# Routing in two halves, gathers ahead of scatters, and one block for the experts and the final sum

### What is the reference?

```python
# SEQ 1024, D 1024, 32 experts of width 256 in 4 groups of 8, float32
x = x + merged @ w_out[l]                     # output projection
h = rms_norm(x, norm_ffn_gain[l])
x = x + hier_moe(h, ...)

def hier_moe(h, ...):
    g_prob = softmax(hf @ w_group + b_group)
    g_top, g_idx = top_k(g_prob, 1)           # one group of eight experts
    e_logits = (hf @ w_router + b_router).reshape(t_, N_GROUPS, EXPERTS_PER_GROUP)
    e_top, e_idx = top_k(e_logits[group], 2)  # two experts in it
    e_w = softmax(e_top) * g_top
    for e in range(N_EXPERTS):
        a = silu(hf @ w_gate[e]) * (hf @ w_up[e])
        y = y + gates[:, e:e + 1] * (a @ w_down[e])
```

### Which lines change?

EARLY becomes 4 instead of 5. VectorE prepares its constants at the start of the output projection's block and chooses the first four tiles before it takes up the residual of tile 6. TensorE does the logits of tile 6 ahead of the first count. The row number is multiplied into O instead of R. GpSimd issues the gather of tile t+3 before a scatter, and the scatter is that of tile t-2. The reads of the results, the sum and the stores move into the experts' block; there they wait on a semaphore that GpSimd raises when the last scatter has landed.

```diff
-        EARLY = T - 3
+        EARLY = T // 2
...
+                    logits(T - 2)
                     pe.wait_ge(need_tot, 1)
                     ranks(pe, 0, EARLY).then_inc(r_psum, 1)
-                    logits(T - 2)
                     transposes_h2(T - 1, 1)
                     logits(T - 1)
...
+                    link = Chain(dve, r_dve)
+                    v = nc.vector
+                    dve.wait_ge(r_iota, 2)
+                    link(v.tensor_copy(io[:], iot[:]))
...
                     low_tile(0, 0, 1)
...
                     n = T // 2 - 1
+                    dve.wait_ge(lg_ready, 1 + EARLY)
+                    choose(link, 0, EARLY)
+                    dve.sem_inc(need_tot, 1)
                     tile(n, 0)
                     take_logits(T - 4)
...
                     residual(T - 1, 1, n + 1)
                     take_logits(T - 3)
                     normalise(T - 1, 1, n + 1)
-                    dve.wait_ge(lg_ready, 1 + EARLY)
-                    choose(link, 0, EARLY)
-                    dve.sem_inc(need_tot, 1)
                     take_logits(T - 2)
...
-                        link(v.tensor_tensor(R[:, c, :, :], R[:, c, :, :], last(row1[:, c, :], P), ALU.mult))
...
-                    v.tensor_tensor(O[:], io[:, 0:TILES].unsqueeze(1).unsqueeze(1).broadcast_to([P, 2, T, TILES]),
-                                    last(tile_[:], TILES), ALU.is_equal).then_inc(need_slots, 1)
+                    link(v.tensor_tensor(O[:], io[:, 0:TILES].unsqueeze(1).unsqueeze(1).broadcast_to([P, 2, T, TILES]),
+                                         last(tile_[:], TILES), ALU.is_equal))
+                    v.tensor_tensor(O[:], O[:], last(row1[:], TILES), ALU.mult).then_inc(need_slots, 1)
...
+            def read(eng, c):
+                eng.wait_ge(all_stored, 4)
+                for t in range(T):
+                    eng.dma_start(yc[c][t][:], y_t[t + c * T]).then_inc(yc_in[t][0], 16)
...
                     for t in range(NE):
-                        if t >= 1:
-                            scatter(t - 1)
                         if t + 3 < NE:
                             pool.wait_ge(hgT_psum, t + 1)
                             gather(t + 3)
+                        if t >= 2:
+                            scatter(t - 2)
+                    scatter(NE - 2)
                     scatter(NE - 1)
...
                     over_tiles(pool, over, over_tile)
+                    pool.sem_inc(all_stored, 1)
...
                     over_tiles(act, over, over_tile)
+                    read(act, 0)
```

More of the change, by code:

```diff
@@ L1606, in tile @@
                         normalise(i * 2 + u, u, i + 1)
+                    link = Chain(dve, r_dve)
+                    v = nc.vector
+                    dve.wait_ge(r_iota, 2)
+                    link(v.tensor_copy(io[:], iot[:]))
+                    link(v.tensor_copy(row1[:], row1_i[:]))
+                    link(v.tensor_scalar(rv4[:], io[:, 0:NG], -1.0, float(NG), ALU.mult, ALU.add))
+                    link(v.tensor_scalar(rv8[:], io[:, 0:EPG], -1.0, float(EPG), ALU.mult, ALU.add))
+                    link(v.tensor_scalar(thr[:], io[:, 0:T - 1], 1.0, float(P), ALU.add, ALU.mult))
+                    link(v.tensor_copy(incl[:, 0, :], before[0:NE, 0:NE]))
+                    link(v.tensor_tensor(incl[:, 1, :], before[0:NE, 0:NE], ident[0:NE, 0:NE], ALU.add))
                     low_tile(0, 0, 1)
@@ L1782, in layer_kernel @@
             o_free = sem("o_free")
+            yc = [[at(f"yc{c}{t}", [P, D], F32, 32 + 8 * t + 4 * c) for t in range(T)] for c in range(2)]
+            yc_in = [(s, NE // WR * 32) for s in wgu_in] + [(s, NE // WR * 16) for s in wdn_in]
+            all_stored = hg_clear
+            added = sem("added")
+            out_stored = sem("out_stored")
+            def read(eng, c):
+                eng.wait_ge(all_stored, 4)
+                for t in range(T):
+                    eng.dma_start(yc[c][t][:], y_t[t + c * T]).then_inc(yc_in[t][0], 16)
             def over_experts(eng, step):
@@ L1844, in _ @@
                     over_tiles(sp, over, over_tile)
+                    read(sp, 1)
+                    for t in range(T):
+                        sp.wait_ge(added, t * 2 + 2)
+                        sp.dma_start(out_t[t], x2[:, t, :]).then_inc(out_stored, 16)
+                    sp.wait_ge(out_stored, 16 * T)
                 @block.gpsimd
@@ L2091, in _ @@
                     over_tiles(dve, over, over_tile)
[L2093 to L2110, removed]
                     for t in range(T):
@@ L2120, in _ @@
                                                        op0=ALU.mult, op1=ALU.add).then_inc(added, 1)
[L2122 to L2128, removed]
 def kernel(**inputs):
```

### What did one profiled run look like?

One profiled execution on the slowest core, in us unless ns is written; L12 is line 12 of the kernel. 1 busy time (PEld: TensorE's weight loads), 2 busy tenths in 40 slices (PEclk: granted clock), 3 DMA queues, 4 the chain that ended last, 5 costly groups with the idle time before them and its releaser, 6 DMA issues. The chain is left out here.

```text
span 1415.4 us, 15279 instructions
## 1 busy us (share of the span) xinstructions
PE 1234.8 (87%) x5972; PEld 911.1 (64%) x5972; DVE 725.0 (51%) x1109; ACT 499.8 (35%) x704; POOL 109.5 (8%) x85
## 2 busy tenths in 40 slices
PE   5999999989997898898899998994499999999950
PEld 4888776776774665666566667884366666666630
DVE  4501225565544853594322215335667777776725
ACT  4422145355442533633311105231244445444500
POOL 0000000000000000000000000000112232233210
PEclk9999999999999999899899999996599999999985
DMA  5221400100010112113215204221758898899709
GB/s 196 73 97 52 125 0 31 48 17 31 1 35 26 38 53 67 53 38 97 90 41 183 73 36 164 75 73 37 302 223 339 329 351 340 333 358 362 277 34 356
DMA packets 51916, 192.92 MB, mean 136 GB/s; under 512 B 10225, under 2 KB 14594, under 8 KB 38274
## 3 DMA queue, kind: packets, MB, share of 16 engines
q1 hardware_dynamic: 40322, 166.74, 32.4%
q0 software_dynamic: 9216, 16.80, 3.2%
q10 hardware_dynamic: 2304, 8.39, 1.5%
HBM read 175.11 MB, written 33.55 MB: 147 GB/s over the span
## 5 line engine op out<-in xcount | busy, mean ns | idle before, releaser
L2021 DVE TENSOR_TENSOR wguL<-wgu,wguH 128x2048 fp32r<-128x2048 f32 x64 | 145.8, 2282 | 3.0 <-ACT wguH L1980 3.0
L1980 ACT CAST wguH<-wgu 128x2048 fp32r<-128x2048 f32 x64 | 118.7, 1904 | 20.9 <-PEq L1653 20.9
L171 PE MATMUL ps<-hH,gwH 128*128 128x512 f32 x256 | 112.3, 439 | 10.7 <-ACT gs L201 9.5
L1812 PE MATMUL ps<-wdn,avT 128*128 128x512 f32 x256 | 116.4, 598 | 1.9 <-DVE avT L2032 1.9
L1920 PE MATMUL ps<-wguH,hgH 128*128 128x512 f32 x256 | 113.9, 445 | 4.7 <-DVE hgL L2027 4.7
L171 PE MATMUL ps<-hL,gwH 128*128 128x512 f32 x256 | 103.8, 406 | 0.0
L171 PE MATMUL ps<-hH,gwL 128*128 128x512 f32 x256 | 103.6, 405 | 0.0
L1920 PE MATMUL ps<-wguL,hgH 128*128 128x512 f32 x256 | 101.7, 397 | 0.0
L1920 PE MATMUL ps<-wguH,hgL 128*128 128x512 f32 x256 | 101.5, 397 | 0.0
L1857 POOL DMA_INDIRECT y_rows<-ys,row_id x32 | 68.5, 2141 | 244.3 <-DVE ys L2046 237.5
L1812 PEld LDWEIGHTS ps<-wdn,avT 128*128 128x128 f32 x256 | 46.7, 192 | 48.9 <-issue 46.5
(11 more groups left out here) (304 smaller groups left out, 2401.6 us busy)
## 6 DMA issues: line engine op xcount, KB each, us to landing
wgu<-in_w_gate SPq DMA_DIRECT2D x32, 1024.0 KB, 9.1
wgu<-in_w_up SPq DMA_DIRECT2D x32, 1024.0 KB, 12.6
wdn<-in_w_down SPq DMA_DIRECT2D x32, 1024.0 KB, 7.0
xin<-in_x SPq DMA_DIRECT2D x16, 512.0 KB, 3.6
gw<-in_wd SPq DMA_DIRECT2D x16, 512.0 KB, 3.9
w_raw<-in_wqk SPq DMA_DIRECT2D x6, 1024.0 KB, 5.4
wv_raw<-in_wv SPq DMA_DIRECT2D x2, 2048.0 KB, 8.5
gw<-in_wd SPq DMA_DIRECT2D x16, 256.0 KB, 4.5
```

The source lines that it names most:

```text
L171: mm = pe.matmul(ps[:, bank, :], w[n % 2][:, piece], h[:, k, half * HALF:(half + 1) * HALF], start=(k == 0 and m == 0), stop=(k == KD - 1 ...
L1812: mm = pe.matmul(ps[:, 5 + n, :], avT[u][:, c, :], wdn[w][:, c, n * HALF:(n + 1) * HALF], start=(c == 0), stop=(c == 1))
L1980: nc.scalar.copy(wguH[w % 2][:, :, ks, :], wgu[w][:, :, ks, :]).then_inc(wguH_ready, 1)
L2021: nc.vector.tensor_tensor(wguL[w][:, :, ks, :], wgu[w][:, :, ks, :], wguH[w % 2][:, :, ks, :].bitcast(F32), ALU.subtract).then_inc(wguL_re ...
```

### How long did it take before?

| what | value |
|---|---|
| median of 3 runs | 1413.66 us (1411.42 to 1423.13) |
| profiled execution | 1417.15 us, span 1415.4 us |
| granted TensorE clock, mean | 0.94 |
| PE busy | 1234.8 us (87%) |
| DVE busy | 725.0 us (51%) |
| ACT busy | 499.8 us (35%) |
| DMA, mean | 136 GB/s |

### Did it help?

The changed kernel takes 1394.07 us (median of 4 runs, 1391.18 to 1398.35); the kernel before takes 1418.02 us (median of 4, 1411.42 to 1423.13). The profiled execution took 1394.81 us, its span is 1393.1 us.

The account below looks back on a forecast made before the run. The prediction took the end as one chain of three stages, routing, experts and last reads: 1413.7 - 9 - 13 - 6.5, about 1385 us, range 1377 to 1394.

Parts of the forecast that it names:

- all 13.0 us: Experts: TensorE's waits for gathered rows after the first 8.9 us one all go, with gathers issued some 20 us sooner.
- no new wait: Experts: after taking 13 us off, no other wait appears, though the weight stream comes faster than 339 GB/s.
- the strongest way to the other side: Experts: DMA saturates, weights land late, 11.5 us per expert, plus 29, about 1427 us; slower by over 1% 0.02.
- the order of issue: Experts: the 13.0 us of waits come from gathers issued behind scatters, only one tile ahead of use.
- 9 forecast: Routing: sum of all its terms, minus 9 us.
- little more: Routing: gain beyond about 9 us where tile 6's transposes and logits follow while TensorE is still fast; no separate size.
- two multiplications less, one more and a larger last choice: Routing: two multiplications on R go, one on O comes, minus 1.5 us; last choice of four tiles, plus 1.
- TensorE's wait of 9.08 us for the choice: Routing: TensorE idles until five tiles' counts are chosen; early choice and logits first recover about 9 us.
- The charge for the constants at the start: Projection: seven small constants ahead of the first low tile delay it, plus 1 us.
- The tail: End: results read back sooner after the last scatter lands, in one block, minus 6.5 us; additions and stores unchanged.
- The 2 us set down for the branch and the semaphore: End: some 2 us remain for the branch and the semaphore when the reads share one block.

### Why the prediction missed, and where

The forecast was 1385 us, 28.5 us less than 1413.7 us; measured were 1394.07 us against 1418.02 us, a ratio of 0.9848 (0.9822 to 0.9875). The direction was right, the size was not.

**The main cause of the gain, and of the miss, lies in the experts.** Before, TensorE waited 13.0 us in 12 waits for rows gathered only one tile ahead (and 8.9 us for the first ones). The forecast took all 13.0 us off and said that no new wait would come. The old waits did go: with the old order of gathers and scatters put back into the changed kernel they returned as 12.3 us, and the ratio rose to 0.9896. But the stage from the first gather to the last result shrank by only 9.4 us, from 356.7 to 347.2. The step that failed is "no new wait". The forecast had itself quoted the DMA engines as 0.89 busy at 339 GB/s (1050 to 1200 us), and named late weights as the strongest way to the other side, but only as a whole outcome, at 11.5 us a step and 1427 us; the sum had nothing for them. They came, in a smaller size, 10.25 us a step on average. Between 1160 and 1300 us the engines were 0.94 busy at 357 GB/s, before the change 0.91 at 346; an up-weight load landed 18.2 us after its issue and not 12.7, and ScalarE waited 27.6 us in 20 waits for late weights; part of that reached TensorE. The proof is the changed kernel with half of each later down-weight load left out: TensorE was busy all of the 140 us looked at, a step took 10.02 us, 28 steps (from the first scatter to the 29th) took 280.5 us against 287.0 with all weights, and the ratio fell to 0.9782.

The size can be seen beforehand. A step loads three pieces of 1 MB (3.15 MB) and gathers and scatters some 0.5 MB (16.8 MB in 32 tiles), so by this estimate about 3.7 MB, and a step of 10.0 us asks for about 370 GB/s. The engines moved 354 GB/s from 1044 to 1154 us, while the steps still took 10.0 us. The first eight steps took 80.2 us and the next twenty 206.9, and of ScalarE's 27.6 us of waits only 0.6 us lie before 1130 us. That fits a shortfall that is first met from the weights' four buffers; no run with another number of buffers tested it.

**The waits for rows had two causes, and the forecast named one.** It put them down to the order of issue. The kernel before, with its old order but half of the later down weights, had no such waits either: a gather landed in 7.1 us instead of 9.8, 28 steps took 280.5 us instead of 297.7, and the time was 1398.77 us (ratio 0.9884). Crowded DMA engines made the gather late, and the short lead exposed it. The change hides the gathers' delay and doesn't shorten it (11.0 us to landing in the changed kernel), so the limit shows up one consumer further on. The steps had 17.2 us to win (297.7 - 280.5), the new order won 10.7 of them (297.7 - 287.0), and the late loads keep 6.5. This profile is the best of its kind: three more with the new order and all weights have 288.7 to 290.5 us for the 28 steps, so the order won 7.2 to 10.7 us and the late loads keep 6.5 to 10.0.

**About the limit of the DMA engines.** The traces show 357 GB/s at a busy share of 0.94 in the experts, and 411 GB/s in the final sum, with half-megabyte reads and stores side by side:

```profile
1366.00:1384.00 18.00, 0.00 (x0) 0.00 (x0) 17.61 (x15) 0.00 (x0) 0.00 (x0) 0.50 1.03 411
```

The share reads 1.03 there, so it is good to a few per cent only. The Trainium skill, page "DMA: Bandwidth & Descriptors", section "Where 436 GB/s comes from", says that the memory's side binds transfers between HBM and SBUF at about 358 GB/s for a core. The experts' 357 GB/s agrees with that number, but the 411 GB/s of the last stage doesn't, so the measurement decides: 358 is no ceiling of this core in this run. The same page's section "Measured (HBM→SBUF, 128 partitions, SWDGE, issued from GpSimd)" has 425 GB/s for a single large transfer with the neighbouring core idle, which the 411 is near. Of the two figures the busy share told more of how near the engines were to their limit. Why the experts' mix of weights, gathers and scatters stops at 357 was not tried and stays open.

**The routing came out as summed, but one of its steps was wrong.** From the projection's first cast to the first gather it took 160.8 us before and 152.2 us after: 8.6 us less, against 9 forecast. (The terms that had a size add up to 8.5; the rest stood for the "little more" below.) By the timelines the projection grew by 0.7 us, TensorE's part from the last projection matmul to the last logits shrank by 8.5, and the part from there to the first gather by 0.8, where 0.5 was forecast for two multiplications less, one more and a larger last choice. TensorE's wait of 9.08 us for the choice went, since the choice now ended at 948.1 us, long before TensorE asked. The charge for the constants at the start was set at 1 us; TensorE's wait there grew from 5.55 to 6.22 us. What the forecast had wrong is the second half, that putting the logits of tile 6 first would give a little more while the engine is still fast. In these profiles it cost 3.2 us: with the counts ahead of those logits again and the choice early, this stretch took 148.95 us, and the kernel 1391.68 us (ratio 0.9791, 0.9757 to 0.9826). TensorE then filled its wait for the transposed tile with the counts, at a granted clock of 1.00 (2.4 GHz); in the changed kernel, after a wait of 1.1 us, the mean granted clock of those logits was 0.60, on its way to 0.50 (1.2 GHz), and the same logits took 3.19 us instead of 1.98 (2.93 to 2.96 us in four more profiles with the logits first). Of the 3.2 us, 1.0 is the counts' own time, now inside a wait, and 2.2 the higher clock. The Trainium skill, page "TensorE: Matmul & The Clock Gate", section "What's actually happening", says that the clock has the two levels 1.2 and 2.4 GHz and is set by how busy TensorE has been recently. The trace agrees in the two levels, 0.50 and 1.00; in the changed kernel TensorE was still busy 2.80 of the 3.80 us ahead of the fall, as this row shows:

```profile
960.20:964.00 3.80, 2.80 (x25) 2.53 (x23) 2.19 (x4) 2.29 (x4) 0.00 (x0) 1.00 0.00 0
```

With the choice moved late and the logits left first, the wait came back with 4.43 us and the stretch took 154.97 us: this measures what the early choice is worth with the changed order, 2.8 us, while with the old order it is 160.8 - 149.0 = 11.8 us, the smaller changes of the routing among them. The two edits are alternatives: each takes the logits out from behind the late choice. The kernel with the counts first has one profile, so the 3.2 us rests on it alone.

**The tail was nearly right.** Forecast were 6.5 us, measured 5.8: from the last result's copy to the first read of the results 14.7 us passed before, 8.9 after. With the last block on its own again the gap was 14.4 us and the ratio 0.9895. The 2 us set down for the branch and the semaphore were 3.2 us on GpSimd's sequencer, from the scatter's landing at 1356.64 to the first read at 1359.87.

**The range.** The measured 1394.07 us lies 0.07 us above its upper end. The kernel before was itself 4.4 us slower in the four runs than in the three that the sum started from (1418.02 against 1413.66 us); by the ratio, the changed kernel beside 1413.66 us is 1392.2 us. That the total came so near is partly luck, as two errors in the experts offset each other: the waits of 13.0 us stood for 17.2 us of longer steps, and the late loads, left out of the sum, took 6.5 to 10.0 us back. By the two traces the three stages gave 23.8 us and not 28.5: 3.6 us were missing in the experts, 0.7 in the tail and 0.4 in the routing.

### What carries over to other kernels?

When a wait on a DMA is removed in a stage whose DMA engines are already 0.89 busy, work out what the new pace asks of them before taking the whole wait off. Here some 3.7 MB in 10.0 us are about 370 GB/s, more than the 354 to 357 that the engines then moved, and late loads took 6.5 to 10.0 of 17.2 us back. The busy share alone looked less alarming: 0.89 times 10.6 / 10.0 is 0.94, and 0.94 was all that this traffic reached, with steps that had already grown past 10.0 us. A run with less of one transfer, on both sides of the change, tells at once whether order or bandwidth held the stage. And where TensorE has small work that is ready and other work that isn't, try the ready part first: here it filled a wait of 1.1 us, and the granted clock stayed at 1.00 for the logits behind it.

### What did the runs show that was not expected?

- Swapping the count matmuls of four tiles and one tile's logits moved the routing by 3.2 us, though both orders are free of a wait of over 1.2 us: the granted clock was 0.60 in the three microseconds of those logits in one order and 1.00 in the other. The four profiles with the changed kernel's routing all have that stretch within 151.9 to 152.2 us, so its scatter is far under 3.2 us; the other order has one profile.
- With the choice late and the logits first, TensorE waited 4.43 us, up to 971.6 us, at a granted clock of 0.50. It was then busy 2.93 of the 3.40 us to 975 us, still at 0.50, and the granted clock from 975 to 978 us was 0.96. The last logits ran there in 1.98 us and not 3.63, so the wait cost less than its length: 2.8 us in place of 4.4.
- In the kernel before, 13.0 us of TensorE's waits stood for 17.2 us of longer steps. One step, from 1301.84 to 1314.65 us by its scatters, took 12.8 us instead of 10.0 with a wait of only 1.9 us in it; the granted clock was 0.83 from 1300 to 1310 us. TensorE's weight loads waited 15.8 us for the same rows, which leaves less to explain; the rest stays open.
